# Layer-0 output stage of a two-layer backbone: the norm's scale and shift moved from the token tiles to the transposed copies

## The chip, the cores and the metric

One Trainium2 chip; the kernel runs on 8 of its cores, one batch element on each, with no exchange between them. The metric is the device time of the slowest core, in microseconds (us), as the median of the runs.

## The reference, cut to what matters

```python
def rms_norm(x, g):
    x32 = x.astype(jnp.float32)
    y = x32 * lax.rsqrt(jnp.mean(x32 * x32, axis=-1, keepdims=True) + EPS)
    return (y * g.astype(jnp.float32)).astype(x.dtype)
# layer_ab (layer 0), last lines
y = jnp.concatenate([y_a, y_b], axis=-1) * jax.nn.silu(z)     # y_a: conv + layer norm + silu, y_b: attention
x = x + gate * (y @ w_out)
# layer_cd (layer 1), first lines
h = rms_norm(x, norm_g) * (1 + scale) + shift
u = h @ w_in
```

Here x is 2048 tokens by 1024 channels, and there are 256 context tokens with a gate, scale and shift of their own: 18 tiles of 128 tokens (16 and 2). The change concerns `h` of layer 1: for every token a factor rstd, for every channel the factor g·(1+scale) and the summand shift. The kernel needs it with the channels on the partitions (`HT`, 8 chunks `k` of 128 channels by 2304 tokens, bf16).

## The kernel before, in words

The program is one list of instructions for each engine, written out by hand, with semaphores between them. After set-up come layer 0's projections, attention with the convolution beside it (PE, ACT bound), then the stage of this case, "out0", then `phase_end` (L207: every engine drains and waits for all five), the Fourier branch of layer 1, another `phase_end`, and the neighbourhood attention with the last projection.

The stage out0 (functions `sp_out0`, `pool_out0`, `pe_out0`, `act_out0`, `dve_out0`) is written as 20 slots, b = 0..4 (blocks of 512 tokens, the last of 256) by j = 0..3. The slot number of the tile that comes out is t = 4(b-1)+j, so the tiles lag the gate projections by one block. After the slots comes a tail with tiles 16 and 17. In slot (b, j):

- PE: two gate projections of block b (L1021, 8 matmuls each, the two banks used in turn), from slot 3 on the transposes of tile t-3 (`turn`, L1046), then the output projection of tile t (`project`, L1038, two halves of 8 matmuls; half u = 2t + half goes to bank 4 + u%3), and in j = 1 the layer-norm sums of block b+1 (L1000, L1006). The tail puts six projections of layer 1's Fourier gate (`four_zproj`, L1084) between the turns.
- ACT: three silus of the gates (L1130, L1132, L1135), in j = 0 four squares of block b+1 (L1104), `square1` of tile t-1 (L1140), the copy of the transposed tile t-3 to HT (`act_ht`, L305), in j = 3 the layer norm's statistics (L1112 to L1121, with two table loads).
- DVE: the layer norm's centring for channel group j+1 (L1190, L1192), the two products by the gates (L1198, L1200), `residual(t)` (for each half the product by GATE, L1214, and the addition of x, L1216, into LXN[t%2]), in j = 2 `stats` (L1180, which waits for ACT's L1112), then `modulate1(t-1)` (L1223: x·rstd·A1, with rstd per token and A1 along the channels; L1227: + S1, to bf16 in HB1), in j = 3 the first centring of the next block.
- POOL: rstd of a tile in two small instructions (L309, L311); at t = 14 it waits until all 40 gate projections are done and then issues two loads of 2 MB of weights (L211).
- SP's queue: for each tile it waits for residual(t), issues the store of x (L971), and right behind it the load of x for tile t+1 (L960; tiles 0 to 3 are loaded ahead). XB has four buffers; modulate1 uses XB[t%4] as scratch, so a load waits for modulate1(t-3) as well.

A1 and S1 hold layer 1's scale and shift broadcast to 128 partitions (L955, L956: four DMAs of 512 KB, issued at the end of the attention). In every tile the path is: project(t) and load(t), residual(t), square1, rstd, modulate1, turn, act_ht.

Of the kernel before, what the change touches and what calls it, by code (L numbers as in the profile page):

```python
# [7 lines left out]
F32 = mybir.dt.float32  # L8
# [5 lines left out]
D = 1024  # L14
# [3 lines left out]
NT = 18  # L18
# [98 lines left out]
def build():  # L117
# [60 lines left out]
    SC32 = sb("SC32", [128, 16], F32)  # L178
    CCSC = sb("CCSC", [128, 256], BF16)
    WC = sb("WC", [128, 4, 128], BF16)  # L180
    AR_BYTES = 88 * 1024
# [11 lines left out]
    s_bar = sem("phase_ends")  # L193
    o_act, o_dve, o_pool = Own(sem("act_own")), Own(sem("dve_own")), Own(sem("pool_own"))
    d_w0, d_w1 = sem("w0_landed"), sem("w1_landed")
# [19 lines left out]
    d_id, d_vl, d_cw4, d_c16 = sem("ident_landed"), sem("vecs_landed"), sem("convw_landed"), sem("ccsc_wc_landed")  # L215
    su_pe, su_dve, su_act, su_pool = sem("setup_pe"), sem("setup_dve"), sem("setup_act"), sem("setup_pool")
    AR.reset()
# [40 lines left out]
    nm_sq, nm_ms, nm_rs, nm_t, nm_hb = sem("norm_squares"), sem("norm_meansq"), sem("norm_rstd"), sem("norm_scaled"), sem("norm_h")  # L258
    nm_tr, nm_ev = sem("norm_transposed"), sem("ht_written")
    ar_pe, ar_b, ar_t, ar_st = sem("row_products"), sem("row_bias_landed"), sem("rows_done"), sem("rows_stored")  # L260
# [81 lines left out]
    def pool_setup(pool):  # L342
        pool.memset(NHB[:], -0.5).then_inc(su_pool, 1)
        for i in range(4):
            pool.dma_start(out=SLOT[i], in_=w_ada_d[0].rearrange("(k q) n -> q k n", q=128)[:, :, i * 512:(i + 1) * 512]).then_inc(d_pl[i], 16)
        wload(pool, W0, d_cg, w_in_d[0], 512, 512, 512)
        wload(pool, W0, d_w0, w_in_d[0], 0, 512)
        pool.dma_start(out=WKV, in_=w_in_d[0].rearrange("(k q) n -> q k n", q=128)[:, :, 1536:1792]).then_inc(d_kv, 16)
        wload(pool, W1, d_w1, w_in_d[0], 1024, 512)
        for c0, c1 in ((0, 15), (2063, 2078), (2334, 2352)):  # L350
            pool.memset(GLB[:, :, c0:c1], 0.0).then_inc(cv_z, 1)
        pool.memset(VA0, 1.0).then_inc(cv_z, 1)
        for t in range(4):
# [179 lines left out]
    def sp_l0(sp):  # L533
# [19 lines left out]
        for h in range(8):  # L553
            cc, (c0, cn, blocks) = h // 2, HALVES[h % 2]
            if h >= 2:
                sp.wait_ge(cv_tap, 5 * (cc - 1) + (2 if h % 2 == 0 else 5))
            for sh in range(4):
                for g in range(4):
                    sp.dma_start(out=X4s[h % 2][32 * sh:32 * (sh + 1), g, 0:cn],
                                 in_=GLB[32 * g:32 * (g + 1), cc, c0 + sh:c0 + sh + cn]).then_inc(cv_x4[h % 2], 16)  # L560
# [353 lines left out]
    d_bg = sem("gate0_broadcast")  # L914
    lo_pe, lo_t, lo_x, d_bc = sem("l0_out_projected"), sem("l0_out_gated"), sem("l0_out_xn"), sem("ada_broadcast")
    AR.off = 0
# [17 lines left out]
    AR.off = a_temps  # L934
    A1 = AR.alloc([2, D], F32)
    S1 = AR.alloc([2, D], F32)
    LSQ = [LSQa, AR.alloc([4, 512], BF16)]
# [13 lines left out]
    def sp_out0(sp):  # L951
        sp.wait_ge(cv_tap, 20)
        sp.wait_ge(ar_st, 128)
        for w in range(2):
            sp.dma_start(out=S1[:, w, :], in_=ada_rows[w, 1024:2048].partition_broadcast(128)).then_inc(d_bc, 16)  # L955
            sp.dma_start(out=A1[:, w, :], in_=ada_rows[w, 2048:3072].partition_broadcast(128)).then_inc(d_bc, 16)  # L956
        def load(t):
            if t >= 4:
                sp.wait_ge(nm_hb, NT + t - 3)
            sp.dma_start(out=XB[t % 4], in_=xsrc(0, t)).then_inc(d_x[t % 4], 16)  # L960

        load(0)
        load(1)
        sp.wait_ge(at_y, len(UNITS))
        for w in range(2):
            sp.dma_start(out=GATE[:, w, :], in_=ada_rows[w, 0:1024].partition_broadcast(128)).then_inc(d_bg, 16)
        load(2)
        load(3)
        for t in range(NTL):
            sp.wait_ge(lo_x, 2 * (t + 1))  # L970
            sp.dma_start(out=xs1[t * 128:(t + 1) * 128, :], in_=LXN[t % 2]).then_inc(d_st[t % 2], 16)  # L971
            if 3 <= t < NT - 1:
                load(t + 1)
        load(17)
# [3 lines left out]
    def pool_out0(pool):  # L980
        for t in range(NT):
            if t == 14:
                pool.wait_ge(lz_pe, 40)
                wload(pool, W0, d_fz, w_in_d[1], 2048, 512, 512)
                wload(pool, W0, d_w0, w_in_d[1], 1536, 512)
            pool_rstd(pool, NT + t, t)

    def z_bank(u):
        return bank(2 + (u % 6 if u < 8 else u % 2))

    def pe_out0(pe):
# [17 lines left out]
        def gate(b, c):  # L1009
# [15 lines left out]
        def project(t):  # L1025
# [7 lines left out]
            for half in range(2):  # L1033
                u = 2 * t + half
                if u >= 3:
                    pe.wait_ge(lo_t, u - 2)
                for k in range(KC):
                    m = pe.matmul(bank(4 + u % 3), YT[:, k, t * 128:(t + 1) * 128], WO[:, k, half * 512:(half + 1) * 512],  # L1038
                                  start=(k == 0), stop=(k == KC - 1))
                m.then_inc(lo_pe, 1)  # L1040

        def turn(t):
            pe.wait_ge(nm_hb, NT + t + 1)
            pe.wait_ge(nm_ev, NT + t)
            for k in range(KC):
                m = pe.transpose(bankb(7)[:, k * 128:(k + 1) * 128], HB1[t % 3][:, k * 128:(k + 1) * 128], identb[:])  # L1046
            m.then_inc(nm_tr, 1)

        stats(0)
        pe.wait_ge(d_w0, w0_at['z0'])  # L1050
# [47 lines left out]
    def act_out0(act):  # L1098
# [38 lines left out]
        def square1(t):  # L1137
            act.wait_ge(lo_x, 2 * (t + 1))
            act.wait_ge(nm_sq, NT + t)
            act.activation(NJUNK[:], LXN[t % 2], AF.Square, accum_out=SS[:, t:t + 1]).then_inc(nm_sq, 1)  # L1140

# [3 lines left out]
        for b in range(5):  # L1145
            act.preload_act_table_set('silu_and_others')
            for j in range(4):
# [4 lines left out]
                if t >= 1:  # L1152
                    square1(t - 1)
                if t >= 3:
                    act_ht(act, NT + t - 3, t - 3)
                if j == 3 and b + 1 < 5:
                    stats(b + 1)
        square1(15)
        act_ht(act, NT + 13, 13)
        act_four_silu(act, 0)  # L1160
        square1(16)
        act_ht(act, NT + 14, 14)
        act_four_silu(act, 1)
        square1(17)
        act_ht(act, NT + 15, 15)
        act_four_silu(act, 2)
        act_four_silu(act, 3)
        act_ht(act, NT + 16, 16)
        act_four_silu(act, 4)
        act_four_silu(act, 5)  # L1170
        act_ht(act, NT + 17, 17)

    def dve_out0(dve):
# [28 lines left out]
        def residual(t):  # L1202
            dve.wait_ge(d_x[t % 4], xt_at['out0', t])
            if t >= 2:
                dve.wait_ge(nm_t, NT + t - 1)
                dve.wait_ge(nm_sq, NT + t - 1)
                dve.wait_ge(d_st[t % 2], 16 * min(t // 2, 8))
            for half in range(2):
# [3 lines left out]
                if u == 0:  # L1212
                    dve.wait_ge(d_bg, 32)
                dve.tensor_tensor(LXN[t % 2][:, sl], bank(4 + u % 3), GATE[:, wsel(t), sl], op=ALU.mult).then_inc(lo_t, 1)  # L1214
                dve.wait_ge(lo_t, u + 1)
                dve.tensor_tensor(LXN[t % 2][:, sl], LXN[t % 2][:, sl], XB[t % 4][:, sl], op=ALU.add).then_inc(lo_x, 1)  # L1216

        def modulate1(t):
            dve.wait_ge(nm_rs, NT + t + 1)
            dve.wait_ge(lo_x, 2 * t + 2)  # L1220
            if t == 0:
                dve.wait_ge(d_bc, 64)
            dve.scalar_tensor_tensor(XB[t % 4], LXN[t % 2], RS[:, t:t + 1], A1[:, wsel(t), :], op0=ALU.mult, op1=ALU.mult).then_inc(nm_t, 1)  # L1223
            dve.wait_ge(nm_t, NT + t + 1)
            if t >= 3:
                dve.wait_ge(nm_tr, NT + t - 2)
            dve.tensor_tensor(HB1[t % 3], XB[t % 4], S1[:, wsel(t), :], op=ALU.add).then_inc(nm_hb, 1)  # L1227

        stats(0)
        centre(0, 0)  # L1230
        attn_tail(dve, len(UNITS) - 1)
        for b in range(5):
            for j in range(4):
# [6 lines left out]
                if j == 2 and b + 1 < 5:  # L1240
                    stats(b + 1)
                if t >= 1:
                    modulate1(t - 1)
                if j == 3 and b + 1 < 5:
                    centre(b + 1, 0)
        for t in (16, 17):
            residual(t)
            modulate1(t - 1)
        modulate1(17)

# [237 lines left out]
    d_ac, ac_at = d_pl + [sem("pool_slot4_landed"), sem("pool_slot5_landed")], [16, 16, 16, 16, 0, 0]  # L1488
    d_ot, ot_at = d_st + [sem("store4"), sem("store5")], [128, 128, 0, 0, 0, 0]
    XN = [AR.alloc([D], F32) for _ in range(4)] + XT  # L1490
# [515 lines left out]
```

## Time and profile before

| | us |
|---|---|
| median of the runs (three) | 1125.89 |
| lowest run | 1124.42 |
| the profiled execution, its own time | 1127.67 |
| its span, slowest core (core 2) | 1125.7 |
| spans of the 8 cores | 1114.5 to 1125.7 |

The profile's span runs from the first to the last instruction of the slowest core; the execution's own time is about 2 us longer. PE is busy for 86% of the span, ACT for 61%, DVE for 58%, POOL for 10%. Busy time of an engine is an average over stages with different limits, so a change in one stage must be read from that stage: in core 2 the stage out0 lies between about 518.8 and 709.2 us. The rows further down are of core 2. In the page "<-" after an idle time names what ended it; "issue" is time in which an engine waited for nothing that the profile shows.

### The profile page before, as it was taken

The numbers are of one execution on the slowest core, as the hardware profiler recorded it, in microseconds if no ns is written. First come the engines' busy times: TensorE is split into PE (matmuls) and PEld (weight loads), VectorE is DVE, ScalarE is ACT, GpSimd is POOL, SyncE is SP. The second block draws the span as 40 slices with busy tenths as digits, with TensorE's granted clock in tenths as the row PEclk, the third lists the DMA queues.
The fourth block names the chain that finished last, engine by engine and source line by source line (L and its number), as shares of the span: only waits on it lengthen the run. The fifth ranks groups of instructions, "written<-read, shape, count | busy, mean of one in ns | idle before, by whom it ended". The sixth has DMA issues, their size and how long they took to land.

```text
span 1125.7 us, 20200 instructions; the slowest of 8 cores (1114.5 to 1125.7 us)
## 1 busy us (share of the span) xinstructions
PE 969.4 (86%) x6750; PEld 397.4 (35%) x6820; DVE 652.6 (58%) x993; ACT 688.1 (61%) x903; POOL 111.4 (10%) x167
## 2 busy tenths in 40 slices
PE   4779898788999998999988876989899899988774
PEld 1234444432333332333434443433343333323331
DVE  1458686656244353435887885542315877775767
ACT  1266764599999998998655642312137776764422
POOL 4032010000000000000010122000000100001213
PEclk9989999999999999999989998999899999999987
DMA  9994552582021212431123355222320404044646
GB/s 176 174 257 81 123 95 39 91 157 49 21 50 41 50 39 51 76 114 59 58 92 112 113 137 144 94 29 23 62 29 1 57 1 66 1 94 75 150 107 230
DMA packets 58337, 96.20 MB, mean 85 GB/s; under 512 B 17399, under 2 KB 39383, under 8 KB 57853
## 3 DMA queue, kind: packets, MB, share of 16 engines
q0 software_dynamic: 39376, 38.47, 23.7%
q1 hardware_dynamic: 18862, 56.43, 15.6%
q8 instruction: 59, 0.97, 0.3%
q14 instruction: 40, 0.33, 0.1%
HBM read 100.53 MB, written 16.81 MB: 104 GB/s over the span
## 4 chain that ended last, share of the span: by engine, by line
PE 53%; DVE 14%; issue 11%; ACT 10%; DMA 10%; DVEq 1%; POOL 1%; another core or an unknown queue 0%; ACTq 0%; SPq 0%; POOLq 0%
PE PS L1654 6%; PE PS L785 6%; DMA YT<-w_ada 5%; ACT ARENA L858 5%; PE PS L800 5%; PE PS L1554 3%; PE PS L1021 3%; PE PS L812 3%; PE PS L1631 3%; PE PS L1315 2%; PE PS L608 2%; PE PS L829 2%; PE PS L1666 2%; PE PS L1686 2%; PE PS L1084 2%
## 5 line engine op out<-in xcount | busy, mean ns | idle before, releaser
L858 ACT ACTIVATE ARENA<-PS 128x1024 bf16<-128x1024 f32 x292 | 274.1, 1048 | 10.8 <-PE PS L785 9.3
L1748 ACT ACTIVATE ARENA<-PS 128x1024 bf16<-128x1024 f32 (+1 forms) x112 | 108.2, 993 | 64.8 <-PE PS L1666 64.7
L785 PE MATMUL PS<-ARENA 64*128 64x512 bf16 x576 | 114.0, 388 | 11.8 <-ACT ARENA L858 7.9
L1654 PE MATMUL PS<-HT,W 128*128 128x512 bf16 (+1 forms) x395 | 90.5, 371 | 3.3 <-issue 2.7
L800 PE MATMUL PS<-ARENA 128*64 128x512 bf16 x584 | 92.9, 398 | 0.4 <-ACT ARENA L858 0.4
L1038 PE MATMUL PS<-ARENA,YT 128*128 128x512 bf16 x278 | 70.5, 405 | 9.9 <-DVE ARENA L1214 8.4
L785 PEld LDWEIGHTS PS<-ARENA 64*128 64x128 bf16 x576 | 31.9, 93 | 119.9 <-issue 119.9
L1021 PE MATMUL PS<-HT,W 128*128 128x512 bf16 (+1 forms) x318 | 67.9, 367 | 6.4 <-ACT ARENA L1135 6.3
L895 DVE TENSOR_SCALAR YT<-PS,VT 128x512 bf16<-128x512 f32 (+1 forms) x20 | 13.9, 696 | 99.5 <-PE PS L829 99.5
L1554 PE MATMUL PS<-W,YT 128*128 128x512 bf16 x249 | 61.9, 406 | 9.6 <-DVE YT L1799 4.5
L1686 PE MATMUL PS<-ARENA 128*64 128x512 bf16 (+3 forms) x288 | 49.9, 347 | 15.7 <-DVE ARENA L1810 15.7
L1810 DVE TENSOR_TENSOR ARENA<-ARENA 128x1024 bf16<-128x1024 bf16 (+3 forms) x112 | 52.9, 507 | 15.5 <-ACT ARENA L1748 15.4
L812 PE MATMUL PS<-ARENA 128*32 128x256 bf16 x1168 | 59.6, 281 | 0.8 <-DVE ARENA L886 0.8
L1790 DVE RECIPROCAL ARENA<-ARENA 128x512 f32<-128x512 f32 x16 | 53.6, 3353 | 1.6
L309 POOL TENSOR_SCALAR MSQ<-SS 128x1 f32<-128x1 f32 x36 | 20.3, 564 | 339.6 <-ACT NJUNK L1140 225.3
L1654 PEld LDWEIGHTS PS<-HT,W 128*128 128x128 bf16 x416 | 37.1, 98 | 46.5 <-issue 10.3
L305 ACT ACTIVATE HT<-PS 128x1024 bf16<-128x1024 bf16 x36 | 36.5, 1014 | 27.1 <-PE PS L330 26.6
L829 PE MATMUL PS<-ARENA,XTB 128*32 128x512 bf16 (+1 forms) x640 | 45.2, 359 | 6.4 <-DVE YT L895 6.4
L1666 PE MATMUL PS<-ARENA 64*128 64x512 bf16 (+3 forms) x288 | 43.3, 334 | 5.0 <-DVE ARENA L1777 2.6
L1021 PEld LDWEIGHTS PS<-HT,W 128*128 128x128 bf16 x320 | 31.5, 99 | 39.8 <-issue 9.7
L1689 PE MATMUL PS<-ARENA 128*64 128x512 bf16 (+3 forms) x288 | 45.3, 330 | 0.0
L1038 PEld LDWEIGHTS PS<-ARENA,YT 128*128 128x128 bf16 x288 | 28.6, 103 | 45.0 <-issue 18.6
(222 smaller groups left out, 1578.9 us busy)
## 6 DMA issues: line engine op xcount, KB each, us to landing
YT<-w_ada POOLq DMA_DIRECT2D x12, 1024.0 KB, 12.5
XTB<-x SPq DMA_DIRECT2D x16, 512.0 KB, 8.3
xs<-ARENA SPq DMA_DIRECT2D x16, 512.0 KB, 2.9
W<-w_in POOLq DMA_DIRECT2D x6, 1024.0 KB, 30.7
out<-ARENA SPq DMA_DIRECT2D x12, 512.0 KB, 5.9
ARENA<-ARENA SPq DMA_DIRECT2D x64, 82.7 KB, 2.1
ARENA<-x SPq DMA_DIRECT2D x10, 512.0 KB, 6.1
ARENA<-ARENA SPq DMA_DIRECT2D x64, 65.8 KB, 2.0
```

The source lines that it names most:

```text
L785: m = pe.matmul(to, k, QT[64 * h:64 * (h + 1), p, b * 512:(b + 1) * 512], start=True, stop=True)
L800: pe.matmul(bank(4 + u % 2)[64 * h:64 * (h + 1), :], VA0[:, kt, 128 * h:128 * h + 64], PTs[n % NPT][:, h, :], start=first, stop=last)
L812: m = pe.matmul(bank(6)[r:r + 32, 0:256], VA0[:, kt, 64:96], PTs[n % NPT][:, h, half * 256:(half + 1) * 256], start=first, stop=last)
L829: m = pe.matmul(bank(7)[32 * g:32 * (g + 1), 0:pn], WQ[:, cc * 32 + g * 8 + j, :], X4s[hf][:, g, p0 + 4 * j:p0 + 4 * j + pn], start=(j == ...
L858: act.activation(PTs[n % NPT], PSt[n % 2][:, :].rearrange("p (a n) -> p a n", a=2), AF.Exp, scale=0.125).then_inc(at_e, 1)
L1021: m = pe.matmul(z_bank(u)[:, 0:bn], W0[:, k, c * 128:(c + 1) * 128], HT[:, k, b0:b0 + bn], start=(k == 0), stop=(k == KC - 1))
L1038: m = pe.matmul(bank(4 + u % 3), YT[:, k, t * 128:(t + 1) * 128], WO[:, k, half * 512:(half + 1) * 512], start=(k == 0), stop=(k == KC - 1))
L1554: m = pe.matmul(bank(out_bank(t, half)), YT[:, k, t * 128:(t + 1) * 128], W1[:, k, 0:512] if half == 0 else W0[:, k, 512:1024], start=(k = ...
L1654: m = pe.matmul(bank(6 + f % 2)[:, 0:tn], Wn[:, k, w0:w0 + 128], HT[:, k, t0:t0 + tn], start=(k == 0), stop=(k == KC - 1))
L1666: m = pe.matmul(PSt[n % 2][:, h * 512 + o * 128:h * 512 + (o + ni) * 128], KNs[hg % 2][64 * h:64 * (h + 1), j * 128:(j + 1) * 128], QBs[hg ...
L1686: pe.matmul(bank(4)[64 * h:64 * (h + 1), q0:q0 + ni * 128], VA[:, j, hg, 128 * h:128 * h + 64], PT[n % 3][:, h, o * 128:(o + ni) * 128], s ...
L1748: act.activation(PT[n % 3][:, :, 0:used], PSt[n % 2][:, :].rearrange("p (h q) -> p h q", h=2)[:, :, 0:used], AF.Exp).then_inc(ne_a, 1)
```

## The change

The tokens' part and the channels' part of the modulation are taken apart. ACT multiplies the tile by rstd alone (`normed`, Copy with a scale per partition, f32 to bf16). The tiles are transposed in pairs: chunks 0 to 3 of two tiles in bank 6, chunks 4 to 7 in bank 7, each chunk 256 columns wide. When both are there, ACT copies bank 6 to HT in four instructions (`ht_pair`, Identity with a scale and a bias per partition), and DVE bank 7 in four (tensor_scalar, multiply and add). The scale and shift stand as columns in ADAC: two small DMAs read them as 32 rows of 128 (ADAR), PE transposes these once at the start of the stage, and DVE copies the result. The broadcasts A1 and S1 are gone, and so is modulate1. LXN has four buffers in place of two. The output projection has two banks (4 and 5) in place of three. A load no longer waits for modulate1(t-3) but for residual(t-4).

```diff
@@ sp_l0
+            if h == 2:
+                sp.wait_ge(ar_st, 128)
+                for w in range(2):
+                    sp.dma_start(out=ADAR[16 * w:16 * (w + 1), :], in_=ada_rows[w, 1024:3072].rearrange("(k p) -> k p", p=128)).then_inc(d_bc, 16)
@@ buffers
-    A1 = AR.alloc([2, D], F32)
-    S1 = AR.alloc([2, D], F32)
+    LXN += [AR.alloc([D], F32), AR.alloc([D], F32)]
@@ sp_out0
-        sp.wait_ge(ar_st, 128)
-        for w in range(2):
-            sp.dma_start(out=S1[:, w, :], in_=ada_rows[w, 1024:2048].partition_broadcast(128)).then_inc(d_bc, 16)
-            sp.dma_start(out=A1[:, w, :], in_=ada_rows[w, 2048:3072].partition_broadcast(128)).then_inc(d_bc, 16)
         def load(t):
             if t >= 4:
-                sp.wait_ge(nm_hb, NT + t - 3)
+                sp.wait_ge(lo_x, 2 * (t - 3))
@@ pe_out0
+            if u == 5:
+                pe.wait_ge(ac_out, 1)
...
-                if u >= 3:
-                    pe.wait_ge(lo_t, u - 2)
+                if u >= 2:
+                    pe.wait_ge(lo_t, u - 1)
                 for k in range(KC):
-                    m = pe.matmul(bank(4 + u % 3), YT[:, k, t * 128:(t + 1) * 128], WO[:, k, half * 512:(half + 1) * 512],
+                    m = pe.matmul(bank(4 + u % 2), YT[:, k, t * 128:(t + 1) * 128], WO[:, k, half * 512:(half + 1) * 512],
...
         def turn(t):
             pe.wait_ge(nm_hb, NT + t + 1)
-            pe.wait_ge(nm_ev, NT + t)
+            if t % 2 == 0:
+                pe.wait_ge(nm_ev, NT + t // 2)
+                pe.wait_ge(nm_ed, t // 2)
             for k in range(KC):
-                m = pe.transpose(bankb(7)[:, k * 128:(k + 1) * 128], HB1[t % 3][:, k * 128:(k + 1) * 128], identb[:])
+                c0 = (k % 4) * 256 + (t % 2) * 128
+                m = pe.transpose(bankb(6 + k // 4)[:, c0:c0 + 128], HB1[t % 3][:, k * 128:(k + 1) * 128], identb[:])
             m.then_inc(nm_tr, 1)
 
+        pe.wait_ge(cv_out, 20)
+        pe.wait_ge(d_bc, 32)
+        pe.transpose(bank(7)[:, 0:32], ADAR[:], ident32[0:32, 0:32]).then_inc(ac_pe, 1)
@@ act_out0
+        def normed(t):
+            act.wait_ge(nm_rs, NT + t + 1)
+            if t >= 3:
+                act.wait_ge(nm_tr, NT + t - 2)
+            act.activation(HB1[t % 3], LXN[t % 4], AF.Copy, scale=RS[:, t:t + 1]).then_inc(nm_hb, 1)
+
+        def ht_pair(p):
+            act.wait_ge(nm_tr, NT + 2 * p + 2)
+            if p == 0:
+                act.wait_ge(ac_out, 1)
+            for k in range(4):
+                shift, scale = ada_cols(k, wsel(2 * p))
+                m = act.activation(HT[:, k, p * 256:(p + 1) * 256], bankb(6)[:, k * 256:(k + 1) * 256], AF.Identity, scale=scale, bias=shift)
+            m.then_inc(nm_ev, 1)
...
                 if t >= 1:
                     square1(t - 1)
-                if t >= 3:
-                    act_ht(act, NT + t - 3, t - 3)
+                if t >= 2:
+                    normed(t - 2)
+                if t >= 4 and t % 2 == 0:
+                    ht_pair(t // 2 - 2)
                 if j == 3 and b + 1 < 5:
                     stats(b + 1)
         square1(15)
-        act_ht(act, NT + 13, 13)
+        normed(14)
+        ht_pair(6)
         act_four_silu(act, 0)
+        normed(15)
         square1(16)
-        act_ht(act, NT + 14, 14)
         act_four_silu(act, 1)
         square1(17)
-        act_ht(act, NT + 15, 15)
+        normed(16)
+        ht_pair(7)
         act_four_silu(act, 2)
+        normed(17)
         act_four_silu(act, 3)
-        act_ht(act, NT + 16, 16)
         act_four_silu(act, 4)
         act_four_silu(act, 5)
-        act_ht(act, NT + 17, 17)
+        ht_pair(8)
@@ dve_out0
+        def ht_pair(p):
+            dve.wait_ge(nm_tr, NT + 2 * p + 2)
+            for k in range(4, KC):
+                shift, scale = ada_cols(k, wsel(2 * p))
+                m = dve.tensor_scalar(HT[:, k, p * 256:(p + 1) * 256], bankb(7)[:, (k - 4) * 256:(k - 3) * 256], scale, shift,
+                                      op0=ALU.mult, op1=ALU.add)
+            m.then_inc(nm_ed, 1)
+
+        dve.wait_ge(ac_pe, 1)
+        dve.tensor_copy(ADAC[:], bank(7)[:, 0:32]).then_inc(ac_out, 1)
         stats(0)
...
                 if j == 2 and b + 1 < 5:
                     stats(b + 1)
-                if t >= 1:
-                    modulate1(t - 1)
+                if t >= 4 and t % 2 == 0:
+                    ht_pair(t // 2 - 2)
                 if j == 3 and b + 1 < 5:
                     centre(b + 1, 0)
-        for t in (16, 17):
-            residual(t)
-            modulate1(t - 1)
-        modulate1(17)
+        residual(16)
+        ht_pair(6)
+        residual(17)
+        ht_pair(7)
+        ht_pair(8)
```

`ada_cols(k, w)` returns the two columns of ADAC for chunk k; `residual` waits for nm_hb of tile t-4 and the store of tile t-4 in place of tile t-2's. SP's loop of stores and loads keeps its order.

## Rows read from the trace of the kernel before

**Rows 1.** The page's chain, shares of the span by engine.
```profile
PE 53%; DVE 14%; issue 11%; ACT 10%; DMA 10%; DVEq 1%; POOL 1%; another core or an unknown queue 0%; ACTq 0%; SPq 0%; POOLq 0%
```

**Rows 2.** The chain in order of time: start us, us, what.
```profile
655.13 0.70 DVE ARENA L1216
...
656.31 4.38 DMA XTB<-x
661.05 0.70 DVE ARENA L1214
...
664.42 5.77 DMA ARENA<-x
...
673.93 9.48 DMA ARENA<-x
...
687.15 4.62 DMA XTB<-ctx
...
707.88 1.09 ACTq L207
```

**Rows 3.** Timeline of DVE: start, busy us, instruction, [idle before <-what ended it].
```profile
566.40 0.69 DVE L1180 SCALAR_TENSOR_TENSOR ARENA<-PS,ARENA 128x512 f32<-128x512 f32 x1 [4.61 <-ACT ARENA L1112]
567.01 1.28 DVE L1223 SCALAR_TENSOR_TENSOR XTB<-ARENA,RS 128x1024 f32<-128x1024 f32 x1
568.39 1.23 DVE L1227 TENSOR_TENSOR ARENA<-XTB,ARENA 128x1024 bf16<-128x1024 f32 x1
...
570.74 0.69 DVE L1214 TENSOR_TENSOR ARENA<-PS,GATE 128x512 f32<-128x512 f32 x1
...
611.38 0.69 DVE L1216 TENSOR_TENSOR ARENA<-ARENA 128x512 f32<-128x512 f32 x1
...
647.05 0.69 DVE L1216 TENSOR_TENSOR ARENA<-ARENA 128x512 f32<-128x512 f32 x1
...
699.72 0.69 DVE L1216 TENSOR_TENSOR ARENA<-ARENA,XTB 128x512 f32<-128x512 f32 x1
```

**Rows 4.** Timeline of PE, the same columns.
```profile
562.94 0.61 PE L1046 MATMUL PS<-identb,ARENA 128*128 128x128 bf16 x8
...
583.10 1.01 PE L1046 MATMUL PS<-identb,ARENA 128*128 128x128 bf16 x8 [1.28 <-ACT HT L305]
583.90 5.04 PE L1038 MATMUL PS<-ARENA,YT 128*128 128x512 bf16 x16
...
594.41 3.62 PE L1038 MATMUL PS<-ARENA,YT 128*128 128x512 bf16 x16
...
601.32 0.61 PE L1046 MATMUL PS<-identb,ARENA 128*128 128x128 bf16 x8
...
617.60 3.51 PE L1021 MATMUL PS<-HT,W 128*128 128x512 bf16 x8 [2.63 <-ACT ARENA L1135]
...
633.07 3.62 PE L1021 MATMUL PS<-HT,W 128*128 128x512 bf16 x16
...
684.62 3.57 PE L1038 MATMUL PS<-ARENA,YT 128*128 128x512 bf16 x8 [4.71 <-DVE ARENA L1214]
```

**Rows 5.** Three stretches: us, busy of PE, PEld, DVE, ACT, POOL, granted clock, DMA.
```profile
583.00:590.00 7.00, 6.85 (x29) 3.32 (x31) 6.04 (x9) 3.57 (x6) 1.95 (x3) 0.73 0.46 152
590.00:602.00 12.00, 11.95 (x68) 5.90 (x68) 9.19 (x13) 5.57 (x9) 1.22 (x2) 1.00 0.37 129
...
617.00:622.00 5.00, 4.40 (x19) 1.89 (x20) 4.70 (x8) 5.00 (x11) 0.97 (x2) 0.66 0.00 0
```

**Rows 6.** Groups by line and shape, 518 to 710 us: busy us, mean ns.
```profile
L1140 ACT ACTIVATE NJUNK<-ARENA 128x1024 bf16<-128x1024 f32 x18 | 19.0, 1053 | 28.9 <-DVE ARENA L1216 28.9
...
L1180 DVE SCALAR_TENSOR_TENSOR ARENA<-PS,ARENA 128x256 f32<-128x256 f32 x1 | 0.4, 424 | 2.7 <-ACT ARENA L1112 2.7
```

**Rows 7.** Two lines with a scalar per partition: duration ns min/median/max.
```profile
L636 ACT ACTIVATE ARENA<-PS,VT x20: 465/680/682, 82.3 to 230.5; 128x512 f32<-128x512 f32 x16, 128x256 f32<-128x256 f32 x4
...
L895 DVE TENSOR_SCALAR YT<-PS,VT x20: 477/751/753, 264.1 to 492.6; 128x512 bf16<-128x512 f32 x16, 128x256 bf16<-128x256 f32 x4
```

More of the change, by code:

```diff
@@ L179, in build @@
     CCSC = sb("CCSC", [128, 256], BF16)
+    ADAR = sb("ADAR", [32, 128], F32)
+    ADAC = sb("ADAC", [128, 32], F32)
     WC = sb("WC", [128, 4, 128], BF16)
@@ L193, in build @@
     s_bar = sem("phase_ends")
-    o_act, o_dve, o_pool = Own(sem("act_own")), Own(sem("dve_own")), Own(sem("pool_own"))
+    o_dve = Own(sem("dve_own"))
     d_w0, d_w1 = sem("w0_landed"), sem("w1_landed")
@@ L215, in build @@
     d_id, d_vl, d_cw4, d_c16 = sem("ident_landed"), sem("vecs_landed"), sem("convw_landed"), sem("ccsc_wc_landed")
-    su_pe, su_dve, su_act, su_pool = sem("setup_pe"), sem("setup_dve"), sem("setup_act"), sem("setup_pool")
+    su_pe, su_dve, su_act = sem("setup_pe"), sem("setup_dve"), sem("setup_act")
     AR.reset()
@@ L258, in build @@
     nm_sq, nm_ms, nm_rs, nm_t, nm_hb = sem("norm_squares"), sem("norm_meansq"), sem("norm_rstd"), sem("norm_scaled"), sem("norm_h")
-    nm_tr, nm_ev = sem("norm_transposed"), sem("ht_written")
+    nm_tr, nm_ev, nm_ed = sem("norm_transposed"), sem("ht_written"), sem("ht_written_by_dve")
     ar_pe, ar_b, ar_t, ar_st = sem("row_products"), sem("row_bias_landed"), sem("rows_done"), sem("rows_stored")
@@ L342, in pool_setup @@
     def pool_setup(pool):
-        pool.memset(NHB[:], -0.5).then_inc(su_pool, 1)
+        pool.memset(NHB[:], -0.5)
         for i in range(4):
@@ L914, in build @@
     d_bg = sem("gate0_broadcast")
-    lo_pe, lo_t, lo_x, d_bc = sem("l0_out_projected"), sem("l0_out_gated"), sem("l0_out_xn"), sem("ada_broadcast")
+    lo_pe, lo_t, lo_x, d_bc = sem("l0_out_projected"), sem("l0_out_gated"), sem("l0_out_xn"), sem("ada_rows_back")
+    ac_pe, ac_out = sem("ada_columns"), sem("ada_columns_copied")
     AR.off = 0
@@ L934, in build @@
     AR.off = a_temps
-    A1 = AR.alloc([2, D], F32)
-    S1 = AR.alloc([2, D], F32)
+    LXN += [AR.alloc([D], F32), AR.alloc([D], F32)]
+    AR.off = a_temps + 16 * 1024
     LSQ = [LSQa, AR.alloc([4, 512], BF16)]
@@ L970, in sp_out0 @@
             sp.wait_ge(lo_x, 2 * (t + 1))
-            sp.dma_start(out=xs1[t * 128:(t + 1) * 128, :], in_=LXN[t % 2]).then_inc(d_st[t % 2], 16)
+            sp.dma_start(out=xs1[t * 128:(t + 1) * 128, :], in_=LXN[t % 4]).then_inc(d_st[t % 4], 16)
             if 3 <= t < NT - 1:
@@ L974, in sp_out0 @@
         load(17)
-        sp.wait_ge(d_st[0], 16 * 8)
-        sp.wait_ge(d_st[1], 16 * 8)
+        for i in range(4):
+            sp.wait_ge(d_st[i], 16 * 4)
     def pool_out0(pool):
@@ L986, in pool_out0, with ada_cols @@
             pool_rstd(pool, NT + t, t)
+    def ada_cols(k, w):
+        return ADAC[:, 16 * w + k:16 * w + k + 1], ADAC[:, 16 * w + 8 + k:16 * w + 8 + k + 1]
     def z_bank(u):
@@ L1139, in square1 @@
             act.wait_ge(nm_sq, NT + t)
-            act.activation(NJUNK[:], LXN[t % 2], AF.Square, accum_out=SS[:, t:t + 1]).then_inc(nm_sq, 1)
+            act.activation(NJUNK[:], LXN[t % 4], AF.Square, accum_out=SS[:, t:t + 1]).then_inc(nm_sq, 1)
+        def normed(t):
[11 more added lines that the diff above has]
+            m.then_inc(nm_ev, 1)
         act.wait_ge(cv_out, 20)
@@ L1203, in residual @@
             dve.wait_ge(d_x[t % 4], xt_at['out0', t])
[L1204 to L1207, printed above, removed]
+            if t >= 4:
+                dve.wait_ge(nm_hb, NT + t - 3)
+                dve.wait_ge(d_st[t % 4], 16 * (t // 4))
             for half in range(2):
@@ L1213, in residual @@
                     dve.wait_ge(d_bg, 32)
-                dve.tensor_tensor(LXN[t % 2][:, sl], bank(4 + u % 3), GATE[:, wsel(t), sl], op=ALU.mult).then_inc(lo_t, 1)
+                dve.tensor_tensor(LXN[t % 4][:, sl], bank(4 + u % 2), GATE[:, wsel(t), sl], op=ALU.mult).then_inc(lo_t, 1)
                 dve.wait_ge(lo_t, u + 1)
[L1216 to L1227, printed above, removed]
+                dve.tensor_tensor(LXN[t % 4][:, sl], LXN[t % 4][:, sl], XB[t % 4][:, sl], op=ALU.add).then_inc(lo_x, 1)
+        def ht_pair(p):
[7 more added lines that the diff above has]
+        dve.tensor_copy(ADAC[:], bank(7)[:, 0:32]).then_inc(ac_out, 1)
         stats(0)
@@ L1488, in build @@
     d_ac, ac_at = d_pl + [sem("pool_slot4_landed"), sem("pool_slot5_landed")], [16, 16, 16, 16, 0, 0]
-    d_ot, ot_at = d_st + [sem("store4"), sem("store5")], [128, 128, 0, 0, 0, 0]
+    d_ot, ot_at = d_st + [sem("store4"), sem("store5")], [64, 64, 64, 64, 0, 0]
     XN = [AR.alloc([D], F32) for _ in range(4)] + XT
```

## The prediction

> **What bounds the kernel now.** I read the page's chain first, then the chain in order of time over the stage, then the timelines of PE, DVE and ACT slot by slot, and last the granted clock in windows and the durations by shape. On the page PE has 53% of the chain, DVE 14%, DMA 10% [rows 1]; so the question is which of them the stage out0 (190 us) hangs on. The chain in order of time shows two regimes. Until about 640 us PE leads, in slots of 7.4 us (gates 3.45, turn 0.45, project 3.45: a project starts at 594.41, the turn two steps later at 601.32 [rows 4]), with holes where ACT or DVE is late. From about 640 us a ring leads that PE has no part in: residual(t) ends, SP issues the load of x for tile t+1, it lands, residual(t+1) starts. residual(12) ends at 655.8 (the last row of it starts at 655.13), the load is issued at 656.31 and takes 4.38, residual(13) starts at 661.05: 5.3 us of gap, and with 2.9 us of residual 8.2 us a tile [rows 2]. Two later loads take 5.77 and 9.48 us because the weight loads of POOL run beside them, the next one 4.62 [rows 2]. The stage ends when ACT has copied the last tile, drain at 707.88 to 708.97 [rows 2].
>
> **What goes.** modulate1 costs DVE 1.28 + 1.23 us a tile [rows 3], 18 times, 45 us. It is on the path in three ways. In slot 3 DVE waits for the statistics until 566.40, then does modulate1(1) at 567.01 ahead of the gate product and of residual(3), which starts at 570.74 [rows 3]; the next block's centring, the silu behind it and PE's second gate product come late by as much, and that is a hole in PE (the same one a block later is the 2.63 us before 617.60 [rows 4]). In the tail modulate1(17) stands between the last rstd and the last turn. In the load-bound stretch it lies under the DMA and its removal gives nothing. The ring of residual and load stays: SP's loop still issues load(t+1) only behind the store of tile t, so the weaker wait of the load and the four LXN buffers give nothing, which I put at 0. The broadcasts A1 and S1 run under the attention; 0 too.
>
> **What comes.** One DVE pair is four tensor_scalar of 128x256 out of PSUM with two scalars. L895 takes 0.477 us with one scalar [rows 7], L1180 0.424 for the same size [rows 6], and instructions in a row start some 0.08 before the last one's end (566.40 to 567.01 for 0.69 busy [rows 3]). Ends: 4 x 0.34 = 1.4 and 4 x 0.55 = 2.2 us; I take 1.7, near L895. The ACT pair is four Identities with two scalars: L636 takes 0.465 with one [rows 7], so 1.9 us, between 1.0 (what one instruction takes for 1024 elements [rows 6]) and 2.4. `normed` is like L1140, 1.05 us [rows 6], in the place of an act_ht of the same length: nothing net. The transpose of ADAR and its copy at the start: 0 to 0.6 (0.61 is eight transposes [rows 4]); I take 0.3.
>
> The Trainium skill ("VectorE: DVE Perf Modes", section "The perf-mode tier table") lets tensor_scalar with a bf16 PSUM source run at up to twice the rate, where fp32 runs at one. No row here has DVE reading bf16 from PSUM. By it an estimate for the pair would be some 0.5 us less, 4 x 0.13, and the sum below some 2 us less, as four pairs lie on its path.
>
> What costs most is a wait, not an instruction. turn(t) of an even t now waits for both pairs of the tiles before. DVE does its pair behind residual(t) and, in j = 2, also behind `stats`, which waits for ACT's L1112 of the next slot. ACT gets there only after the gate products of that slot: the turn starts at 562.94 and L1180 at 566.40, 3.5 us later [rows 3, 4]. So in slots 7 and 11 PE ends its gates, and then stands for 3.5 + 0.6 (stats) + 1.7 (pair) + 0.1 = 5.9 us. Queued behind the turn on PE is project(t), and residual(t) waits for that. In slots 5, 9, 13, 15 the turn waits for residual(t-1) + 1.7, which is 0 to 5 us. The third output bank, which let PE project a tile ahead, is gone too.
>
> After such holes PE runs slowly for a while. After holes in two places the eight transposes took 1.01 instead of 0.61 and the 16 matmuls 5.04 instead of 3.62, and eight gate matmuls 3.51 instead of about 1.9 [rows 4]; the granted clock is 0.73 and 0.66 in those stretches and 1.00 between [rows 5], so part of each at 1.2 GHz and the rest at 2.4. That is 1.8 and 1.6 us a hole; 684.62 shows the same, 1.7 [rows 4]. I take 1.5 us a hole, ends 0 and 2.3.
>
> **The sum.** "End" is the end of a residual; before, residual(7) ends at 612.1, (11) at 647.7, (17) at 700.4 [rows 3].
> - Start +0.3. residual(3) starts 2.2 us earlier (2.5 of modulate1 less 0.3), at 568.5, and ends at 571.4. Load: residual(4) from 576.7 to 579.6. Its pair 1.7: turn(2) at 581.4, PE idle for 3.2 before. Turn and project 3.9 + 1.5: 586.8. Then layer-norm sums 1.7, gates 3.45, turn 0.45, project 3.45, gates 3.45: gates of slot 7 end at 599.3, before at 601.3 [rows 4]. Gain 2.0.
> - turn(4) at 599.3 + 5.9 = 605.2; project(7) ends 5.4 later, 610.6; end(7) 1.6 behind (last product and addition): 612.2. Before 612.1: the gain is gone.
> - Slots 8 to 11: ring 612.2 + 8.2 = 620.4, pair: turn(6) at 622.2, where PE arrives at 621.4. Then 3.9 + 0.9 + 10.8: gates of slot 11 end at 637.8 (before 633.07 + 3.45 = 636.5 [rows 4]). turn(8): + 3.3 + 0.4 + 1.7 + 0.1 (small block) = 643.3; project(11) 648.7; end(11) 650.3, 2.6 us late.
> - Block 4: end(12) 658.5; turn(10) at 660.3, PE idle since about 656; project(13) 665.7; end(13) 667.3, 3.4 late. The next load escapes the weights (4.4 for 5.77), the one after has them (9.5): end(15) 688.7; end(16) 697.0. Late by 2.0.
> - Tail: turn(14) waits for DVE's pair 6 behind residual(16): 698.8, project(17) 704.2, end(17) 705.8, 5.4 late. Then ACT alone in a row: silu to 706.4, square(17) 1.0, normed(16) 1.0, pair 7 1.9, silu; PE follows with turn(16) and two projections of 1.7, each waiting for a silu, turn(17) at 714.5, pair 8 1.9: 716.9. Before 708.9 (the drain starts at 707.88 with the last copy). Late by 8.0.
>
> So 1127.67 + 8.0 = 1135.7 for the profiled execution, which stands 1.8 above the median: 1133.9 for the median, rounded 1134. That is 0.7% above before; 2% (22.5 us) is about what a measurement of this kernel can tell from no change.
>
> **The rivals.**
> - A, the clock holds and the pairs are short. If no hole costs clock, five times 1.5 go, and the stage ends about where it did: 1124 to 1127, say 1125. For it: some holes are new but shorter than 5 us in the full estimate, and four old ones vanish. Against it: each hole of 2.6 us or more shows slow matmuls behind it [rows 4]. If the DVE pair comes at its lower end as well, 1122.
> - B, faster: the ring of residual and load is the only bound from residual(3) on. Then end(13) is 571.4 + 10 x 8.2 = 653.4 in place of 663.9, 10 us of gain, perhaps 1116 at the end. Against it: the two waits behind `stats` are in the code. For it: DVE and ACT have the room.
> - C, slower by over 2%: the granted clock doesn't come back between the holes, which lie two slots (16 us) apart. PE has 84 us of work in blocks 2 to 4 at full clock; at a mean of 0.73 [rows 5] that is 31 us more, some 8 hidden under the ring: 1126 + 23 = 1149. It decides where a hole stands in every second slot and the level reaches the project behind the next gates. Against it: 1.00 from 590 to 602, right after the slow stretch [rows 5].
> - D, it all hides: stalls of PE lie under the ring of loads and the tail is as before: 1126.
>
> **How the numbers follow.** Forecast 0.58, A 0.22, D 0.08, B 0.07, C 0.05. The forecast's own range is 1129 to 1142 (holes at 1.0 to 2.3, pairs at 1.4 to 2.2). With A and D inside and B and C left out, 8 in 10 lie in 1121 to 1143. Faster by over 2% 0.01, within 2% 0.95, slower by over 2% 0.04.
>
> **What would show it.** The steps are right if, on PE, turn(4) and turn(8) stand 5 to 6 us behind the gates, released by DVE's pair, with the slow matmuls behind; if residual(3) starts near 568.5 and residual(4) by its load; if the distance of residuals is 8.1 to 8.3 in block 4; if turn(14) waits for the pair behind residual(16), and the last Identity of ACT ends some 11 us after the last residual. Wrong: turns without idle time ahead of them, a DVE pair under 1.2 us, or a clock of 1.00 through slots 7 to 12, which would be A; a ring shorter than 8 us would break the sum at its root.

## The result, and the profile after

The changed kernel takes 1136.11 us (median of six runs) against 1126.25 for the kernel before in the same runs: ratio 1.0082, 95% interval 1.0058 to 1.0106, so 10 us slower. The forecast was 1134. The medians are of all runs; the ratios leave out the runs in which the cores of one or both dies (0 to 3, 4 to 7) are slower by several per cent. In the profiled executions the stage, from the first layer-norm sum on PE (L1000, now L1006) to the first matmul of the next phase (L1297, now L1329), takes 189.7 to 191.2 us on the eight cores before (median 190.2) and 199.2 to 203.8 after (median 201.8). The loss lies in this stage: 11.6 us there, against 9.9 in the medians of the runs. What comes behind the stage is shorter by 3.7 us in these two profiles (median of the cores 411.7 in place of 415.4). It is 409.5 to 413.7 in the eight profiles with the change and 414.4 to 415.4 in the three without it; why is open. Four views of the changed kernel follow, of its slowest core, 6, whose stage begins at 516.86 us (518.8 in the rows of before). To lay a time beside those of before, add 1.9.

Timeline of PE (start, busy us, instruction, [idle before <-what ended it]); the turns are now L1057, project is L1046, the gates L1029:

```profile
579.36 0.61 PE L1057 MATMUL PS<-identb,ARENA 128*128 128x128 bf16 x8 [2.86 <-DVE HT L1254]
...
592.34 3.62 PE L1029 MATMUL PS<-HT,W 128*128 128x512 bf16 x15
601.49 1.01 PE L1057 MATMUL PS<-identb,ARENA 128*128 128x128 bf16 x8 [5.54 <-DVE HT L1254]
602.30 4.93 PE L1046 MATMUL PS<-ARENA,YT 128*128 128x512 bf16 x16
...
619.18 0.61 PE L1057 MATMUL PS<-identb,ARENA 128*128 128x128 bf16 x8 [1.14 <-DVE HT L1254]
...
639.97 1.01 PE L1057 MATMUL PS<-identb,ARENA 128*128 128x128 bf16 x8 [5.05 <-DVE HT L1254]
640.78 6.16 PE L1046 MATMUL PS<-ARENA,YT 128*128 128x512 bf16 x16
...
658.78 0.61 PE L1057 MATMUL PS<-identb,ARENA 128*128 128x128 bf16 x8 [4.45 <-DVE HT L1254]
659.23 5.30 PE L1046 MATMUL PS<-ARENA,YT 128*128 128x512 bf16 x15
...
677.31 1.01 PE L1057 MATMUL PS<-identb,ARENA 128*128 128x128 bf16 x8 [5.38 <-DVE HT L1254]
...
699.60 0.61 PE L1057 MATMUL PS<-identb,ARENA 128*128 128x128 bf16 x8 [3.38 <-DVE HT L1254]
```

In [rows 4] the turns at 562.94 and 601.32 had no idle time ahead of them. Now the turns of tiles 2 to 14 with an even number all have: 2.86 us in slot 5, 5.54 in slot 7, 1.14 in slot 9, 5.05 in slot 11, 4.45 in slot 13, 5.38 in slot 15, 3.38 in the tail, each ended by DVE's pair. (turn(0) has no pair to wait for, and turn(16) waits 0.94 us for ACT's.) Behind most of the long ones turn and project run slowly, as at 583.10 and 583.90 in [rows 4].

Timeline of DVE in slots 3, 6 and 7 (L1213 is `stats`, L1254 the pair, L1246 and L1248 the residual):

```profile
565.23 0.69 DVE L1213 SCALAR_TENSOR_TENSOR ARENA<-PS,ARENA 128x512 f32<-128x512 f32 x1 [5.28 <-ACT ARENA L1126]
...
567.03 0.68 DVE L1246 TENSOR_TENSOR ARENA<-PS,GATE 128x512 f32<-128x512 f32 x1
...
593.40 0.69 DVE L1248 TENSOR_TENSOR ARENA<-ARENA 128x512 f32<-128x512 f32 x1
599.38 0.69 DVE L1213 SCALAR_TENSOR_TENSOR ARENA<-PS,ARENA 128x512 f32<-128x512 f32 x1 [5.28 <-ACT ARENA L1126]
599.99 1.36 DVE L1254 TENSOR_SCALAR HT<-PS,ADAC 128x256 bf16<-128x256 bf16 x4
601.26 0.68 DVE L1231 TENSOR_TENSOR YT<-YT,ARENA 128x512 bf16<-128x512 bf16 x1
```

Ahead of residual(3) modulate1 is gone: 1.8 us from L1213 to the residual, where [rows 3] have 4.3. That is the gain. Then the price: residual(6) is over at 594.1, DVE stands 5.28 us until ACT has the statistics, and only then does the pair that turn(4) waits for. The chain in order of time, around slot 12 and from residual(14) on:

```profile
647.84 0.70 DVE ARENA L1248
649.02 5.16 DMA XTB<-x
654.48 0.70 DVE ARENA L1246
...
675.19 0.70 DVE ARENA L1248
676.37 10.64 DMA ARENA<-x
687.31 0.70 DVE ARENA L1246
688.14 6.35 PE PS L1046 x16
...
717.13 1.41 ACTq L209
```

The ring of residual and load of [rows 2] is still there, with loads of 5.16 and 10.64 us in place of 4.38 and 9.48, and the stage still ends with ACT's drain. (The tiles differ for the first: 12 here, 13 in [rows 2]; the second is tile 15 in both.) Two rows of the windows (us, busy of PE, PEld, DVE, ACT, POOL, granted clock, DMA) answer to [rows 5]:

```profile
602.00:610.00 8.00, 8.00 (x35) 3.58 (x34) 4.38 (x7) 2.24 (x3) 0.00 (x0) 0.82 0.05 17
610.00:631.00 21.00, 19.70 (x112) 9.96 (x113) 14.70 (x26) 14.90 (x27) 2.91 (x6) 1.00 0.44 145
```

### The profile page after: what moved, and what is told of

It reads as the page before. It is cut to its first block, busy times and chain, and to the rows that moved or that the text cites. A ratio compares the mean times of both kernels' runs of the same rounds, so it can differ in the third digit from the quotient of the medians.

```text
span 1132.4 us, 20188 instructions; the slowest of 8 cores (1118.2 to 1132.4 us)
## 1 busy us (share of the span) xinstructions
PE 973.2 (86%) x6751; PEld 399.8 (35%) x6821; DVE 621.8 (55%) x994; ACT 706.3 (62%) x939; POOL 100.6 (9%) x167
## 4 chain that ended last, share of the span: by engine, by line
PE 56%; DVE 14%; ACT 10%; issue 10%; DMA 8%; DVEq 1%; ACTq 0%; POOL 0%; SPq 0%; POOLq 0%
PE PS L1686 6%; PE PS L791 6%; ACT ARENA L864 5%; PE PS L806 5%; PE PS L1046 5%; DMA YT<-w_ada 3%; PE PS L1029 3%; PE PS L1586 3%; PE PS L818 3%; PE PS L1663 3%; PE PS L1347 2%; PE PS L835 2%; PE PS L1698 2%; PE PS L1718 2%; PE PS L1098 2%
## 5 line engine op out<-in xcount | busy, mean ns | idle before, releaser
L1046 PE MATMUL PS<-ARENA,YT 128*128 128x512 bf16 x278 | 74.5, 425 | 5.8 <-DVE ARENA L1246 5.0
L1029 PE MATMUL PS<-HT,W 128*128 128x512 bf16 (+1 forms) x318 | 65.7, 361 | 0.1
L1246 DVE TENSOR_TENSOR ARENA<-PS,GATE 128x512 f32<-128x512 f32 x36 | 24.8, 688 | 45.3 <-PE PS L1046 17.2
L1046 PEld LDWEIGHTS PS<-ARENA,YT 128*128 128x128 bf16 x288 | 30.3, 108 | 44.1 <-issue 20.2
L876 DVE COPY ARENA<-ARENA 32x256 f32<-32x256 f32 x144 | 40.9, 284 | 4.1 <-DVE ARENA L895 2.1
L1029 PEld LDWEIGHTS PS<-HT,W 128*128 128x128 bf16 x320 | 31.5, 98 | 32.2 <-issue 2.6
```

Of the source, the lines that this page charges most:

```text
L1029: m = pe.matmul(z_bank(u)[:, 0:bn], W0[:, k, c * 128:(c + 1) * 128], HT[:, k, b0:b0 + bn], start=(k == 0), stop=(k == KC - 1))
L1046: m = pe.matmul(bank(4 + u % 2), YT[:, k, t * 128:(t + 1) * 128], WO[:, k, half * 512:(half + 1) * 512], start=(k == 0), stop=(k == KC - 1))
```

## The experiments

Theory: PE's holes ahead of the even turns, made by the place of DVE's pair in DVE's queue, are the loss, with the slow matmuls behind them; the ring of loads lies beside them and bounds the rest. Rivals: the missing third output bank; ACT, which has more to do; and, once the pair is moved, a residual that comes later by it. Each kernel was timed in turn with the kernel before, and ratios are to it. The changed kernel was not timed beside them, so a difference to it is one between medians (its own ratio is 1.0082), and the length of the stage in the profiles stands beside the small ones.

**E1, the pair ahead of `stats`** (in slots j = 2 alone):

```diff
-                if j == 2 and b + 1 < 5:
-                    stats(b + 1)
                 if t >= 4 and t % 2 == 0:
                     ht_pair(t // 2 - 2)
+                if j == 2 and b + 1 < 5:
+                    stats(b + 1)
```

> The changed kernel, with DVE's pair ahead of stats in the slots j = 2. Theory (PE's holes in slots 7 and 11 come from the pair queued behind stats): the 5.54 and 5.05 us before turn(4) and turn(8) go, and the slow matmuls behind them (1.8 and 3.0 us); the next turns then wait 2 to 4 us for residual + pair, so some 8 to 10 us are won: 1127. Rival 1 (the third output bank is what is missed): nothing moves, 1136. Rival 2 (ACT is too full with its pair): nothing moves, 1136.

Measured: 1126.21 us, ratio 0.998 (0.9958 to 1.0002): the loss of 10 us is gone by an order of two calls on DVE, and the stage takes 189.2 us in the median of the cores, in place of 201.8. The turn of slot 7 is where PE's rows before the change had it, right behind the gates and at full pace; the wait for residual + pair in slot 9 is there in its place, as expected:

```profile
593.33 3.62 PE L1029 MATMUL PS<-HT,W 128*128 128x512 bf16 x15
596.78 0.61 PE L1057 MATMUL PS<-identb,ARENA 128*128 128x128 bf16 x8
597.23 3.62 PE L1046 MATMUL PS<-ARENA,YT 128*128 128x512 bf16 x16
...
615.15 1.01 PE L1057 MATMUL PS<-identb,ARENA 128*128 128x128 bf16 x8 [3.50 <-DVE HT L1254]
```

**E2, the tail**: DVE's `ht_pair(6)` ahead of `residual(16)`.

```diff
+        ht_pair(6)
         residual(16)
-        ht_pair(6)
         residual(17)
```

> The changed kernel, with DVE's pair 6 ahead of residual(16) in the tail, nothing else. Theory: turn(14) no longer waits (3.38 us before it in the changed kernel), project(17) runs while residual(16) does, and the stage ends about 5 us earlier: 1131. Rivals 1 and 2: 1136.

Measured: 1132.99 us, ratio 1.0066 (1.004 to 1.0092), some 3 us won of the 5 expected; the two intervals overlap, but the stage is 6.0 us shorter in the median of the cores (195.8). turn(14) has no wait any more, but project(17) behind it has one, until residual(16) has read the first of its banks:

```profile
697.13 6.16 PE L1046 MATMUL PS<-ARENA,YT 128*128 128x512 bf16 x16 [4.25 <-DVE ARENA L1246]
```

By the code a third bank would not have this wait: with three, the first half of project(17) needs only a bank that residual(15) has read. So with the pair out of the way the two banks may cost something here; how much, no run shows.

**E3, every pair ahead of the residual of its slot**, tail included:

```diff
+                if t >= 4 and t % 2 == 0:
+                    ht_pair(t // 2 - 2)
                 if t >= 0:
                     residual(t)
                 if j == 2 and b + 1 < 5:
                     stats(b + 1)
-                if t >= 4 and t % 2 == 0:
-                    ht_pair(t // 2 - 2)
...
+        ht_pair(6)
         residual(16)
-        ht_pair(6)
```

> The changed kernel, with each DVE pair ahead of the residual of its slot, in the tail too. Theory: no turn waits for DVE any more; what is left is the ring of residual and load, 8.2 us a tile from residual(3) on, which gives some 14 us up to residual(13) and 17 at the end of the stage: 1119, below the kernel before. Rivals 1 and 2: at most a few us, 1133 to 1136. A third rival, that the pair ahead of the residual makes each residual 1.4 us later: 1129.

Measured: 1118.0 us, ratio 0.991 (0.9877 to 0.9943). The third rival falls: residuals wait for loads anyway, so 1.4 us of other work ahead of them is free. PE's rows show what is next: in slots 5, 9, 13 and 15 the turn waits 2.4, 1.6, 2.7 and 1.2 us, now for ACT's pair. The row of slot 9:

```profile
616.14 0.61 PE L1057 MATMUL PS<-identb,ARENA 128*128 128x128 bf16 x8 [1.55 <-ACT HT L1168]
```

**E4, loads ahead**, on the changed kernel. XB allows it since modulate1 no longer uses it as scratch.

```diff
-            if 3 <= t < NT - 1:
-                load(t + 1)
-        load(17)
+            if t < NT - 4:
+                load(t + 4)
```

> The changed kernel, with load(t+4) issued behind the store of tile t in place of load(t+1). If the ring of residual and load bounds block 4, its residuals come 6 to 7 us apart in place of 8.2 and 14.3, and some 12 us are won, 1124; the holes of 5 us in slots 7 and 11 stay. If the holes alone decide, 2 to 3 us are won, 1133.

Measured: 1116.38 us, ratio 0.9906 (0.9879 to 0.9933): 20 us below the changed kernel, 8 more than expected. The holes of slots 7 and 11 stay (5.53 and 5.06 us), slots 13 and 15 shrink to 1.3 us. Counted from the first layer-norm sum, turn(12) comes 10.8 us earlier than in the changed kernel and turn(14) 18.2 us: the step behind turn(12), which the expectation had counted too low, is that load(15) is issued long before the weights and doesn't meet them. What PE waits for there instead, in its timeline, is the weights themselves:

```profile
668.06 0.61 PE L1056 MATMUL PS<-identb,ARENA 128*128 128x128 bf16 x8 [1.28 <-DVE HT L1253]
...
679.58 3.57 PE L1097 MATMUL PS<-HT,W 128*128 128x512 bf16 x8 [3.56 <-DMA W<-w_in]
```

**E5, E3 and E4 together.**

> Both edits together: each DVE pair ahead of the residual (1118 alone) and load(t+4) behind the store of tile t (1116 alone), on the changed kernel. If holes and ring are two costs in different slots, most of both gains is kept and PE is the bound, near 31 us for each full block: 1106 to 1110. If they are one chain seen twice, it stays at 1116.

Measured: 1105.53 us, ratio 0.9795 (0.9756 to 0.9834), 31 us below the changed kernel and 21 below the one before. 18 and 20 us alone give 31 together, so these are two costs that overlap by 7. The stage takes 169.4 us in the median of the cores. This is the version that beats both (whether it is over 2% faster than the kernel before is not settled by the interval). What PE still waits for in it is ACT's pair (2.43, 1.58 and 2.33 us in slots 5, 9 and 13), and the weights, whose loads POOL issues only when all the gates are done:

```profile
664.31 3.57 PE L1097 MATMUL PS<-HT,W 128*128 128x512 bf16 x8 [5.65 <-DMA W<-w_in]
```

**E6, two output banks alone**, on the kernel before:

```diff
-                if u >= 3:
-                    pe.wait_ge(lo_t, u - 2)
+                if u >= 2:
+                    pe.wait_ge(lo_t, u - 1)
...
-                    m = pe.matmul(bank(4 + u % 3), YT[:, k, t * 128:(t + 1) * 128], WO[:, k, half * 512:(half + 1) * 512],
+                    m = pe.matmul(bank(4 + u % 2), YT[:, k, t * 128:(t + 1) * 128], WO[:, k, half * 512:(half + 1) * 512],
```

> The kernel before, with two output banks (4 and 5) in place of three, nothing else of the change. Theory: 0 to 2 us slower, 1127 to 1129, since a residual of the kernel before hangs on DVE or on its load. Rival 1 (the third bank is what the change lost): 1133 or more.

Measured: 1125.17 us, ratio 0.9982 (0.9955 to 1.0009). PE waits more for DVE's read of a bank, and the time does not move. So two banks by themselves cost nothing in the kernel before; that they are not the loss of the changed kernel either follows from E1, which has two banks and no loss.

**E7, loads ahead in the kernel before**: `load(t + 3)` for 1 <= t < 15 behind the store of tile t.

> The kernel before, with load(t+3) behind the store of tile t (modulate1 uses the buffer as scratch, so it can't be t+4). If the ring bounds the kernel before from slot 10 on, it ends 8 to 12 us earlier: 1116. If modulate1's 2.5 us a tile on DVE take its place, 3 us: 1123.

Measured: 1117.75 us, ratio 0.993 (0.9901 to 0.9959). So the ring did bound the kernel before. Against E5, which has its loads ahead too (by four tiles, here three), this is the nearest to a fair price of the change's idea: 12 us in its favour once its waits stand right.

**E8, the holes filled**: ahead of the waits of turn(4) and turn(8), 20 matmuls into a bank that the next project overwrites; they add nothing to the result.

```diff
+            if t in (4, 8):
+                pe.wait_ge(lo_t, 2 * (t + 3) - 1)
+                for i in range(20):
+                    pe.matmul(bank(4), YT[:, i % 4, 0:128], WO[:, i % 4, 0:512], start=True, stop=True)
             pe.wait_ge(nm_hb, NT + t + 1)
```

> The changed kernel, with 20 matmuls of no use (4.3 us) on PE in the holes before turn(4) and turn(8); their result is overwritten by project. It prices the clock alone: the turn is released at the same moment, and if the granted clock stays at full, the 1.8 and 3.0 us of slow matmuls behind it go: project takes 3.6 us in place of 4.93 and 6.16, and 3 to 4 us are won, 1132.5. If the slow matmuls have another cause (PSUM or memory shared with ACT and DVE), nothing changes, or it gets slower by what the filler overhangs: 1136 to 1137.

Measured: 1131.85 us, ratio 1.004 (1.0014 to 1.0067), 4 us below the changed kernel with more work. The two intervals overlap a little, but the stage is 6.0 us shorter in the median of the cores (195.8), and 192.6 to 196.4 us on the eight in place of 199.2 to 203.8. PE's rows:

```profile
596.20 4.48 PE L1054 MATMUL PS<-ARENA,YT 128*128 128x512 bf16 x20
601.90 0.61 PE L1061 MATMUL PS<-identb,ARENA 128*128 128x128 bf16 x8 [1.22 <-DVE HT L1258]
602.35 3.62 PE L1046 MATMUL PS<-ARENA,YT 128*128 128x512 bf16 x15
...
638.05 3.62 PE L1046 MATMUL PS<-ARENA,YT 128*128 128x512 bf16 x16
...
652.68 0.61 PE L1061 MATMUL PS<-identb,ARENA 128*128 128x128 bf16 x8 [3.62 <-DVE HT L1258]
653.12 5.30 PE L1046 MATMUL PS<-ARENA,YT 128*128 128x512 bf16 x15
```

Counted from the end of the gates the turns are released as late as before (5.7 and 5.2 us), yet the projects take 3.62 in place of 4.93 and 6.16, and the granted clock is 1.00 from 602 to 610 (0.82 without the filler). In slot 13, where no filler stands, it is 5.30 as before. So the slow matmuls are the clock, which stands at 1.2 GHz for a part of the stretch behind the idle time; PSUM or memory shared with ACT and DVE is not their cause.

**E9, the weights later**: POOL's two loads behind rstd(15) (`if t == 16`).

> The changed kernel, with the two weight loads of POOL issued behind rstd(15) in place of rstd(13). If the 14.3 us between residual(14) and residual(15) come from load(15) sharing the DMA with them, the distance falls to 8.2 us, and the weights, which are then late, make PE wait ahead of the first projection of the Fourier gate; the time is open, 1132 to 1142. If the load has another reason to be slow, the distance stays above 12 us.

Measured: 1134.7 us, ratio 1.0069 (1.0043 to 1.0096). The first residual product of tile 14 starts at 672.00 and that of tile 15 at 680.17, 8.2 us in place of 14.3, in the timeline of DVE:

```profile
672.00 0.69 DVE L1246 TENSOR_TENSOR ARENA<-PS,GATE 128x512 f32<-128x512 f32 x1 [3.45 <-DMA ARENA<-x]
...
680.17 0.69 DVE L1246 TENSOR_TENSOR ARENA<-PS,GATE 128x512 f32<-128x512 f32 x1 [3.33 <-PE PS L1046]
```

In that of PE, it then stands 13.04 us for the weights:

```profile
699.00 3.57 PE L1098 MATMUL PS<-HT,W 128*128 128x512 bf16 x8 [13.04 <-DMA W<-w_in]
```

So load(15) is slow by the weights, which is shown. Moving them mostly moves the wait: the time is the same within the intervals, while the stage takes 197.7 us in the median of the cores in place of 201.8.

That ACT's fuller queue is not the loss follows from E1 and E3, which leave ACT's work as it is; it was not tried by itself. A third bank on the changed kernel was not tried: no bank is free. In E5 PE has no wait for an output bank left in the stage on any core, so there a third one has nothing to give. In E3 and E5 the waits for ACT's pair show that its queue does count once DVE's pair is out of the way.

## Why the prediction came out so

By landmarks, in us from the first layer-norm sum (the sum of the prediction less 519.1, the profile of the changed kernel: its slowest core, 6, less 516.86, and the median of its eight cores, each from its own first sum):

| | predicted | core 6 | median of eight |
|---|---|---|---|
| turn(2) released | 62.3 | 62.5 | 62.3 |
| gates of slot 7 end | 80.2 | 78.9 | 79.1 |
| turn(4) released | 86.1 | 84.6 | 84.8 |
| end(7) | 93.1 | 92.0 | 92.0 |
| gates of slot 11 end | 118.7 | 117.9 | 117.9 |
| end(11) | 131.2 | 131.7 | 131.6 |
| end(13) | 148.2 | 149.3 | 147.8 |
| end(15) | 169.6 | 173.3 | 170.1 |
| end(16) | 177.9 | 181.3 | 181.4 |
| end(17) | 186.7 | 190.1 | 190.0 |
| stage ends | 197.8 | 201.6 | 201.5 |

- What goes: modulate1's gain came where it was put, in slot 3. DVE's busy time fell by 31 us of 653, and the kernel got slower all the same; E7 shows that what bounded the kernel before was its loads.
- The waits behind `stats`: 5.54 and 5.05 us against 5.9 and 5.5 predicted, released by the instruction named. E1 shows that they, with their consequences, are worth as much as the whole loss.
- The DVE pair is 1.36 us, the ACT pair 1.91 (1.7 and 1.9 predicted). The first is the term that was too large: L1254 takes 0.40 us with two scalars, less than L895's 0.477 with one [rows 7].
- The Trainium skill ("VectorE: DVE Perf Modes", section "The perf-mode tier table") allows bf16 from PSUM up to twice the rate. The row gives 0.40 against 0.477, a saving of 0.08 and not the 0.13 of the estimate, so it is not shown that the faster rate was taken.
- The clock: 1.5 us a hole were taken, for five holes. On core 6 the first, 2.86 us, cost nothing (0.61 and 3.62), the second 1.7, the third 2.9, slot 13's 1.7, the tail's 1.5. The mean was right, the single size was not, and E8 confirms the mechanism. Rival A had the clock holding; it held in one hole of these five. The prediction's "each hole of 2.6 us or more shows slow matmuls behind it" did not hold: in slot 5 the eight cores have holes of 2.57 to 2.91 us, and only on cores 0 and 1 did project take 5.30 in place of 3.62.
- Mis-sized: the ring in block 4. The prediction took 5.3 us from one residual to the next, from one load of 4.38. On core 6 the gaps are 5.95 and 6.88 us (loads of 5.16 and 6.09), and 11.43 with the weights beside where 10.3 was summed. That is most of the 3.7 us by which end(15) is late on that core, and its residuals of block 4 start 8.1 to 14.3 us apart in place of the 8.1 to 8.3 that were given as a sign.
- Core 6 is not typical in this. In the median of the eight cores end(13) and end(15) lie within 0.5 us of the sum, and the lateness comes with load(16): it takes 4.3 to 8.0 us (median 7.3; 4.5 to 6.6 in the kernel before) where the sum took the 4.62 of [rows 2]. On core 0 the chain has `682.01 7.54 DMA XTB<-ctx`. On cores 0 to 5 the weights still have 2.0 to 5.4 us to run when load(16) is issued, in the kernel before at most 0.6. So the term that was too small is the loads of x in the ring on all cores, but at tiles 12 to 15 on core 6 and at tile 16 on most of the others. What makes single loads of core 6 longer with no weights beside them is open.
- Luck in the time: the stage is 3.8 us longer than summed, the time only 2.2 us above the forecast. The sum took the rest of the program as it was, and the profile has what comes behind the stage 3.7 us shorter.
- That "the weaker wait of the load and the four LXN buffers give nothing" fits the change as written, where the ring is still there. But the weaker wait is what makes E4 possible, and the prediction did not see that as the larger prize: in the sum, the ring was a bound to be kept.
- Rival B (1116, the ring alone) is nearly E3, 1118: its price was nearly right, its condition was the order of DVE's queue. Rival C did not come: the clock was back at 1.00 from 610 to 631.

## What to carry to other kernels

When an engine may fill a buffer again only after another has emptied it, the instruction that empties it is on the path. Put it in its engine's queue ahead of everything that waits for something later, above all ahead of an instruction that waits for another engine's next step. Look for loads issued behind the work of the tile before: here loads issued one tile ahead, behind a store, cost 9 us in the kernel before and 20 in the changed one. An idea that takes 31 us of busy time from an engine can lose 10 us by the place of one call and win 21 with that call and the loads moved, 9 of which the kernel before can have too. So judge the idea and its placing apart. And read more than the slowest core: here its lateness came at other tiles than that of the other seven.

## What the runs showed of the hardware

Holes in PE can be followed by matmuls at half the clock (granted clock 0.50 from 599 to 604 us on core 6, 1.2 GHz), but not each is. In the profile of the changed kernel the holes of slots 7 and 11 (5.5 and 5.1 us) were, on all eight cores, and turn and project then took 1.4 to 2.9 us more than at full clock. Those of slot 13 (3.3 to 4.5 us) were on seven cores and on one, with 3.45 us, not; those of slot 5 (2.57 to 2.91 us) on two cores alone, while 2.41 us in E4's and E3's profile were (turn 1.01, project 4.77 and 4.74). Filling two of the holes with useless work is worth 4 us of the time here, 6 us of the stage. A load of 512 KB of x on SP's queue, issued 0.4 us behind a store of the same size, takes 3.9 to 5.8 us for tiles 4 to 13, and 9.2 to 11.9 for tile 15, beside the two weight loads of 1 MB each (profiles before and after, eight cores each).
